# A fused transformer step on one core: weighing the values with the values as stationary operand, in column halves

### What is the reference?

```python
logits = jnp.einsum('bqhgd,bqkhd->bqhgk', qg, k_sel.astype(jnp.float32)) * (HEAD_DIM ** -0.5)
logits = jnp.where(valid[:, :, None, None, :], logits, -jnp.inf)
p = jax.nn.softmax(logits, axis=-1)
o = jnp.einsum('bqhgk,bqkhd->bqhgd', p, v_sel.astype(jnp.float32))
...
a = _rmsnorm(attend(q, k, v, qi, wi, ki), attn_out_g)
r, s_T = _hgrn2(hq, hf, hi, hg, lb, hg_out_g, s0)
mix = jnp.einsum('bte,ed->btd', jnp.concatenate([a, r], axis=-1), w_out)
```

### Which lines change?

The values (128 keys by 64 features) become the stationary operand and the turned weights (128 keys by 128 queries) the moving one; the two heads of a unit go to the two column halves of the array, so that the result has features on the partitions and queries along the row. The slots turn both heads of the same piece, the first through bank 4 and the second through bank 5. The division now goes along the row: VectorE spreads the reciprocals over 64 columns each, TensorE multiplies that with the identity into bank 4, ScalarE copies the product to `spread`, and `out` multiplies by it. GpSimd squares and folds the result, and eight products with a column of ones add up the squares. `hgrn` projects the result as it lies, turns and squares the samples only, and the first half of `w_out` is loaded in the order of the new features.

```diff
...
+            for i in range(NT - 1):
+                at = tile(4 * i)
+                sq = z[:, at, QC:QC + 512]
+                po.wait_ge(s["o"], i + 1)
+                po.tensor_tensor(sq, A[:, at, :], A[:, at, :], ALU.mult).then_inc(s["po"], 1)
+                po.wait_ge(s["po"], 2 * i + 1)
+                po.tensor_tensor(sq[:, 0:256], sq[:, 0:256], sq[:, 256:512], ALU.add).then_inc(s["po"], 1)
+                po.wait_ge(s["po"], 2 * i + 2)
+                po.tensor_tensor(sq[:, 0:P], sq[:, 0:P], sq[:, P:2 * P], ALU.add).then_inc(s["sq"], 1)
...
             def turn(n, q):
 
-                x, c = divmod(q - 2 * first[n], pieces(n))
+                c, x = divmod(q - 2 * first[n], 2)
                 pe.wait_ge(s["e"], 2 * n + x + 1)
                 if q >= 2:
                     pe.wait_ge(s[("pca", "pcd")[q % 2]], q // 2)
+                if n and n % 4 == 0 and q == 2 * first[n]:
+                    pe.wait_ge(s["rbc"], n // 4)
                 for v in range(width(n, c) // P):
                     at = c * 512 + v * P
                     ins = pe.transpose(ps[:, 4 + q % 2, v * P:(v + 1) * P], L[n % 3][:, x, at:at + P], k.ident)
                 ins.then_inc(s["pt"], 1)
 
-            def weigh(n, q):
-                x, c = divmod(q - 2 * first[n], pieces(n))
-                i, h = n // 4, head(n, x)
-                if q == 2 * first[4 * i]:
+            def weigh(n, c):
+
+                m, i, pp = first[n] + c, n // 4, n % 4 // 2
+                if c == 0 and n % 4 == 0:
                     pe.wait_ge(s["ev"], i + 1)
                     if i >= 2:
                         pe.wait_ge(s["o"], i - 1)
-                pe.wait_ge(s[("pca", "pcd")[q % 2]], q // 2 + 1)
+                pe.wait_ge(s["pca"], m + 1)
+                pe.wait_ge(s["pcd"], m + 1)
                 for v in range(width(n, c) // P):
                     u = 4 * c + v
-                    ins = pe.matmul(ps[:, 6 + i % 2, h * HD:(h + 1) * HD], PT[q % 4][:, v, :], z[:, u, VC + (h // 2) * HD:VC + (h // 2 + 1) * HD],
-                                    start=(u == 0), stop=(u == tile(n)))
-                ins.then_inc(s["pv"], 1)
+                    for x in range(2):
+                        kv = VC + (2 * pp + x) * HD
+                        ins = pe.matmul(ps[x * HD:(x + 1) * HD, 6 + i % 2, n % 4 * P:(n % 4 + 1) * P], z[:, u, kv:kv + HD], PT[(2 * m + x) % 4][:, v, :],
+                                        start=(u == 0), stop=(u == tile(n)))
+                ins.then_inc(s["pv"], 2)
+
+            def spread_out(i):
+
+                pe.wait_ge(s["w"], 2 * i + 2)
+                pe.wait_ge(s["pca"], first[4 * i + 4])
+                for a in range(4):
+                    ins = pe.matmul(ps[:, 4, a * P:(a + 1) * P], wide[:, a * P:(a + 1) * P], k.ident, start=True, stop=True)
+                ins.then_inc(s["rb"], 1)
 
...
                     if q:
-                        weigh(owner[q - 2], q - 2)
-                        weigh(owner[q - 1], q - 1)
-            weigh(NU - 1, q)
-            weigh(NU - 1, q + 1)
+                        weigh(*piece[q // 2 - 1])
+                if n % 4 == 3:
+                    spread_out(n // 4)
+            weigh(*piece[-1])
+            pe.wait_ge(s["l"], 2 * first[NU])
+            pe.wait_ge(s["one"], 1)
+            for i in range(NT - 1):
+                pe.wait_ge(s["sq"], i + 1)
+                at = tile(4 * i)
+                ins = pe.matmul(ps[:, 0, at:at + 1], z[:, at, QC:QC + P], ones, start=True, stop=True)
+            ins.then_inc(s["sso"], 1)
 
...
+            def weights(i):
+
+                ve.wait_ge(s["e"], H * i + H)
+                ve.reciprocal(rden[:, H * i:H * i + H], den[:, H * i:H * i + H]).then_inc(s["rd"], 1)
+                ve.wait_ge(s["rd"], i + 1)
+                if i:
+                    ve.wait_ge(s["rb"], i)
+                for pp in range(2):
+                    at = H * i + 4 * pp
+                    ve.tensor_copy(wide[:, pp * 256:(pp + 1) * 256].rearrange("p (g x d) -> p g x d", x=2, d=HD),
+                                   rden[:, at:at + 4].rearrange("p (x g) -> p g x", g=2).unsqueeze(3).broadcast_to([P, 2, 2, HD])).then_inc(s["w"], 1)
+
             def out(i):
-                n = slice(H * i, H * i + H)
-                ve.wait_ge(s["e"], n.stop)
-                ve.reciprocal(rden[:, n], den[:, n]).then_inc(s["rd"], 1)
-                ve.wait_ge(s["rd"], i + 1)
+
+                ve.wait_ge(s["rbc"], i + 1)
                 ve.wait_ge(s["pv"], 2 * first[4 * i + 4])
-                ve.tensor_tensor(A[:, tile(4 * i), :].rearrange("p (h d) -> p h d", d=HD), ps[:, 6 + i % 2, :].rearrange("p (h d) -> p h d", d=HD),
-                                 rden[:, n].unsqueeze(2).broadcast_to([P, H, HD]), ALU.mult).then_inc(s["o"], 1)
-
+                ve.tensor_tensor(A[:, tile(4 * i), :], ps[:, 6 + i % 2, :], spread, ALU.mult).then_inc(s["o"], 1)
+
...
                     turned(n, q + 1)
                     if n % 4 == 0 and n and q == 2 * first[n]:
                         out(n // 4 - 1)
+                    if n % 4 == 3 and q == 2 * first[n]:
+                        weights(n // 4)
             out(NT - 2)
+            ve.wait_ge(s["sso"], 1)
+            ve.tensor_copy(ar.view(k.o_rope, NT - 1), ps[:, 0, 0:NT - 1])
 
...
                     powers(n + 2)
+                if n % 4 == 3:
+                    i = n // 4
+                    act.wait_ge(s["rb"], i + 1)
+                    if i:
+                        act.wait_ge(s["o"], i)
+                    act.activation(spread, ps[:, 4, :], ACT.Copy).then_inc(s["rbc"], 1)
...
-                    sp.dma_start(wa, t["w_out"].rearrange("o (a p) n -> p (o a) n", p=P)[:, 0:4, :]).then_inc(k.s_wo[2], 16)
+                    for x in range(2):
+                        for pp in range(2):
+                            src = t["w_out"][:, 0:512, :].rearrange("o (pp x g d) n -> pp x d (o g) n", pp=2, x=2, g=2)[pp, x]
+                            sp.dma_start(wa[x * HD:(x + 1) * HD, 2 * pp:2 * pp + 2, :], src).then_inc(k.s_wo[2], 16)
...
-            def turn_att(i):
-
-                r = ROWS[i]
-                if i >= 2:
-                    pe.wait_ge(s["at"], i - 1)
-                if i == NPRE:
-                    pe.wait_ge(s["attm"], NQ)
-                    pe.wait_ge(s["trc"], NQ)
-                if i == NT - 1:
...
-                        ins = pe.matmul(ps[0:r, 4 + c, :], turned_to(i)[:, a, 0:r], wa[:, a, c * 512:(c + 1) * 512], start=(a == 0), stop=(a == 3))
+                        ins = pe.matmul(ps[:, 4 + c, :], A[:, i, a * P:(a + 1) * P], wa[:, a, c * 512:(c + 1) * 512], start=(a == 0), stop=(a == 3))
...
-            turn_att(0)
             for i in range(NPRE):
-                if i + 1 < NPRE:
-                    turn_att(i + 1)
                 project_att(i)
...
-            def attention_squares(i):
-                r = ROWS[i]
-                if i:
-                    act.wait_ge(s["ssa"], i)
-                if i == NT - 1:
-                    act.wait_ge(s["ain"], 16)
-                act.activation(sqa[0:r, :], A[0:r, i, :], ACT.Square, accum_out=ssa[0:r, i:i + 1]).then_inc(s["ssa"], 1)
-
-            def columns(i):
-                r = ROWS[i]
-                act.wait_ge(s["pt"], i + 1)
-                if i >= 2:
-                    act.wait_ge(s["pm"], 2 * (i - 1))
-                act.activation(turned_to(i)[:, :, 0:r], ps[:, turned_at(i), :].rearrange("p (a n) -> p a n", n=P)[:, :, 0:r], ACT.Copy).then_inc(s["at"], 1)
...
-                        ve.tensor_scalar(ssa[0:n, a:b], ssa[0:n, a:b], 1.0 / 512, EPS, ALU.mult, ALU.add).then_inc(s["msa"], 1)
+                        ve.tensor_scalar(ssa[0:n, a:b], (pss if m == 0 else ssa[0:n, a:b]), 1.0 / 512, EPS, ALU.mult, ALU.add).then_inc(s["msa"], 1)
...
```

More of the change, by code:

```diff
@@ L467, in obank @@
         return (7, 1, 6)[q % 3]
[L469 to L473, removed]
+    samples = V[:, 4, :].rearrange("p (a n) -> p a n", n=P)
+    pss = ar.view(k.o_rope, NT - 1)
     def staged(n):
@@ L651, in result, with turn_samples @@
                 ins.then_inc(s["o"], 1)
-            def turn_att(i):
-                r = ROWS[i]
-                if i >= 2:
-                    pe.wait_ge(s["at"], i - 1)
-                if i == NPRE:
-                    pe.wait_ge(s["attm"], NQ)
-                    pe.wait_ge(s["trc"], NQ)
-                if i == NT - 1:
-                    pe.wait_ge(s["ain"], 16)
+            def turn_samples():
+                pe.wait_ge(s["attm"], NQ)
+                pe.wait_ge(s["trc"], NQ)
+                pe.wait_ge(s["ain"], 16)
                 for a in range(4):
-                    ins = pe.transpose(ps[:, turned_at(i), a * P:a * P + r], A[0:r, i, a * P:(a + 1) * P], k.ident[0:r, 0:r])
+                    ins = pe.transpose(ps[:, 0, a * P:a * P + NS], A[0:NS, NT - 1, a * P:(a + 1) * P], k.ident[0:NS, 0:NS])
                 ins.then_inc(s["pt"], 1)
             def project_att(i):
```

(73 more changed lines are left out.)

### Where does the old version spend its time?

One profiled execution on the slowest core, in us unless ns is written; L12 is line 12 of the kernel. 1 busy time (PEld: TensorE's weight loads), 2 busy tenths in 40 slices (PEclk: granted clock), 3 DMA queues, 4 the chain that ended last, 5 costly groups with the idle time before them and its releaser, 6 DMA issues. The chain is left out here.

```text
span 1732.0 us, 22547 instructions
## 1 busy us (share of the span) xinstructions
PE 1501.7 (87%) x8428; PEld 788.1 (45%) x8429; DVE 829.8 (48%) x1933; ACT 379.2 (22%) x793; POOL 203.5 (12%) x176
## 2 busy tenths in 40 slices
PE   5998899999999899989779989615999999999960
PEld 3764434556544477765446635312333333333320
DVE  2233579999999754443244818670111111111116
ACT  5013442321111144533253512200000000000002
POOL 0001001100000000011033501000111111111113
PEclk9999999999999999989887999757999999999985
DMA  9112113523333320046663456339899999999825
GB/s 356 55 55 81 50 49 124 177 89 129 135 130 136 117 102 1 2 158 253 267 210 129 130 159 229 127 111 375 266 362 365 356 353 353 352 334 337 269 61 206
DMA packets 133152, 326.96 MB, mean 189 GB/s; under 512 B 15521, under 2 KB 26041, under 8 KB 130426
## 3 DMA queue, kind: packets, MB, share of 16 engines
q1 hardware_dynamic: 116874, 242.61, 39.7%
q0 software_dynamic: 16176, 82.98, 14.6%
HBM read 282.06 MB, written 42.97 MB: 188 GB/s over the span
## 5 line engine op out<-in xcount | busy, mean ns | idle before, releaser
L2730 PE MATMUL banks<-arena 128*64 x1008 | 438.8, 595 | 5.3 <-issue 2.6
L2731 PE MATMUL banks<-arena 128*64 128x512 f32 x1008 | 438.9, 595 | 0.0
L1220 PE MATMUL banks<-arena 128*128 128x512 f32 (+2 forms) x896 | 346.2, 544 | 0.9 <-ACT arena L1349 0.9
L2730 PEld LDWEIGHTS banks<-arena 128*64 128x64 f32 x1008 | 136.7, 137 | 282.6 <-issue 282.6
L1506 DVE TENSOR_SCALAR_CACHE_REDUCE arena<-arena 128x384 uint8<-128x384 f32 (+3 forms) x224 | 246.0, 1141 | 3.4
L1220 PEld LDWEIGHTS banks<-arena 128*128 128x128 f32 x896 | 168.4, 191 | 167.2 <-issue 120.6
L2799 DVE TENSOR_TENSOR arena<-arena,banks 128x256 f32<-128x256 f32 x42 | 15.8, 417 | 263.1 <-PE banks L2731 263.1
L2731 PEld LDWEIGHTS banks<-arena 128*64 128x64 f32 x1008 | 136.6, 137 | 0.0
L2781 ACT ACTIVATE arena<-banks 128x512 f32<-128x512 f32 x21 | 12.5, 597 | 465.9 <-PE banks L2731 465.9
L2810 DVE SCALAR_TENSOR_TENSOR arena<-banks,arena 128x1024 f32<-128x1024 f32 x21 | 27.0, 1284 | 129.5 <-PE banks L2731 129.5
L1781 DVE CUSTOM_DVE_ANT_0 arena<-banks,arena 128x512 f32<-128x512 f32 (+3 forms) x96 | 51.5, 575 | 77.2 <-PE banks L1716 77.1
(11 more groups left out here) (422 smaller groups left out, 1839.2 us busy)
## 6 DMA issues: line engine op xcount, KB each, us to landing
arena<-in_w SPq DMA_DIRECT2D x63, 2048.0 KB, 12.4
arena<-in_ada_w SPq DMA_DIRECT2D x12, 2048.0 KB, 8.6
arena<-in_w_in SPq DMA_DIRECT2D x6, 2048.0 KB, 8.5
arena<-in_ada_final_w SPq DMA_DIRECT2D x4, 2048.0 KB, 8.1
arena<-in_x_prompt SPq DMA_DIRECT2D x4, 1024.0 KB, 8.4
arena<-in_x_prompt SPq DMA_DIRECT2D x8, 512.0 KB, 4.1
tmp_yslot<-arena POOLq DMA_DIRECT2D x8, 512.0 KB, 5.0
tmp_h<-arena POOLq DMA_DIRECT2D x8, 512.0 KB, 3.2
```

What stands on the lines that cost most here:

```text
L1220: ins = pe.matmul(ps[0:m, ring[n] % 2, 0:cols], lhs(a), rhs(a), start=(a == 0), stop=(a == KD - 1))
L2730: pe.matmul(ps[0:HP, bank, :], x[:, 0:HP], Wt[:, bass.ds(at, 1), off:off + width].rearrange("p o a -> p (o a)"), **kw)
L2731: return pe.matmul(ps[HP:P, bank, :], x[:, HP:P], Wt[:, u, off:off + width], **kw)
```

### How fast was the old version?

| what | value |
|---|---|
| time, median of 3 runs | 1730.49 us |
| the profiled execution's own time, and its span | 1733.83 us, 1732.0 us |
| prompt_attention, 596 to 760 us of the span: TensorE, VectorE, ScalarE, GpSimd busy | 155.03, 81.17, 80.63, 2.84 of 164 us |
| granted TensorE clock there, share of full speed | 0.98 |
| hgrn, 889 to 1030 us: TensorE, VectorE, ScalarE, GpSimd busy | 131.69, 73.32, 65.18, 43.47 of 141 us |
| one `turn_att` after hgrn's main loop, start to start of the projection behind it | 994.35 to 994.79 us |
| two slots of the tile with 8 blocks, from one weighing to the one after the next | 617.77 to 625.56 us |

### What did the forecast say?

The prediction took TensorE to bound the prompt attention, with a nearly equal chain through VectorE keeping most of the gain. Its terms, -3 + 13 + 4 - 3 = +11 us, gave 1740 us, range 1724 to 1752 us.

### What happened to the run time?

Run time went up by 1.7%.

The changed kernel takes 1760.93 us (median of 4 runs, 1751.21 to 1762.77), against 1729.16 us for the kernel before in the same runs. The ratio is 1.0166, with a 95% interval of 1.0119 to 1.0213: slower, by 1.2 to 2.1%. Of the four executions of the changed kernel, the one with a mean granted clock of 0.938 took 1751.21 us and the other three, at 0.927 to 0.928, took 1759.31 to 1762.77 us; the profiled one is one of these three. The profiled execution took 1762.55 us, with a span of 1760.8 us, 28.8 us more than the span before.

The account below looks back on a forecast made before the run.

Parts of the forecast that it names:

- The main cause: Prompt attention: halves take about 30 us off TensorE, but a VectorE chain of masks and copy holds slots at 3.76 us.
- The strongest other side: Prompt attention: VectorE's masks and copies slip free, slots follow TensorE's 3.05 us, about 1714 us; chance of faster 0.15.
- The division: Tile boundaries: next turn waits for bank 4 behind two exponentials, 1 to 2.6 us at each of seven, 13 us together.
- The slots: Prompt attention: 0.1 us saved per slot in the widest tile, longer VectorE copies at five to seven blocks; 3 us less.
- The sums of squares: Behind the last prompt attention tile: three GpSimd operations, the sums and a copy add about 4 us.
- HGRN: HGRN stage: transposes and ScalarE copies of about 0.45 us each go, but TensorE stays full; 3 us saved.
- The sum: Whole kernel: -3 + 13 + 4 - 3 = +11 us, for 1740 us, slower by 0.55%.

### Why was the prediction right in its mechanism and wrong in its size?

**The main cause: right.** The changed kernel is slower because a loop through VectorE kept back the time that the halves freed on TensorE, while the new division added 20.4 us. The prediction held that the halves would take some 30 us off TensorE (the weighing of a wide slot went from 1.84 to 1.03 us), and that this loop would keep nearly all of it from the time. In the loop the logits release two masks, the copy of the second turned bank stands behind the masks in VectorE's program, and the next turn waits for the copy. This is what the runs show. With the copy put ahead of the masks and nothing else changed, the kernel took 1731.59 us against 1732.99 us for the kernel before (ratio 0.9997, 0.9983 to 1.0011), so the whole loss of 1.66% was gone, and the stage of the prompt attention went from 189.87 to 159.85 us. The widest slot was reckoned at 3.76 us, though the steps named (3.20 us from the logits to the end of the copy, and 0.5 us of turning) add up to 3.70; it measured 3.90 us with the loop and 3.10 us without it, against 3.89 us before the change. The 0.2 us that the steps lack stand between the end of the copy and the turn (623.71 to 623.85 us) and in the turn itself (0.56 us). The changed kernel also shows that VectorE takes its program in order: the second head was turned by 620.58 us (619.95 + 0.63), and the copy of it began at 623.02 us, as the second mask made way. The Trainium skill says the same in "TensorE: Matmul & The Clock Gate", section "Architectural detail: the array is 16× 32×32, not 1× 128×128" (the queues of ScalarE and VectorE are strictly first in, first out); this trace agrees with it.

**The strongest other side: not taken.** Slots at TensorE's own pace were priced at 3.05 us, with a time of 1714 us. The pace is there once the copy goes first (3.10 us), but the change as made does not have that order; and even with it the kernel took 1731.59 us, in part because the division was dearer than reckoned.

**The division: mis-sized, 13 us against 20.4 us.** The stage without the division took 169.45 us instead of 189.87 us, and without it in the kernel with the copy first 139.44 us instead of 159.85 us, 20.4 us both times. The step that failed is "1 to 2.6 us at each of seven boundaries, 13 us together". It counted that the first turn of the next tile waits for ScalarE, which copies the spread reciprocals only behind two exponentials; it put nothing on the product with the identity and on VectorE's reciprocals ahead of it. In the kernel with the copy first, where the slots leave TensorE little idle time, the products with the identity take 1.16 us a tile by the records, 9.3 us in eight tiles, and TensorE waits 7.1 us for ScalarE's copies and 3.5 us for VectorE's reciprocals, about 20 us together. The groups of that kernel (line 1731 is the product, line 1798 the spreading of the reciprocals):

```profile
L1731 PE MATMUL banks<-arena 128*128 128x128 f32 x64 | 9.3, 288 | 3.5 <-DVE arena L1798 3.5
```

So the wait that was priced at 13 us measured 7.1 us, and what was put at nothing measured 12.8 us. Moving ScalarE's copy ahead of its exponentials took 1.7 us off the stage in the profiles, so its order, on which the prediction put the weight, is the small part there. The times of the whole kernel moved by more (ratios to the kernel before of 0.9997 and 0.9958), and where that lies is open.

**The slots: mis-sized, -3 us against about +2 us.** The slots of the whole stage together were to save 3 us. The stage grew by 25.8 us; less 20.4 us for the division and 3.3 us for the sums at the end, 2.1 us is left for the slots. The worst tile is that of 5 blocks, which went from 20.77 to 28.57 us (from its first turn to that of the next tile), and with the copy first takes 19.49 us. There VectorE copies a head of 512 columns (686 ns) in every second slot, where it had only copied the narrow second pieces (288 ns), so that TensorE waits up to 1.57 us before a turn. The prediction named this growth and put no price of its own on it. It also left out the clock: TensorE's granted clock was 0.88 of full speed in that tile (1.00 before the change) and 0.50 in the last tile (0.99 before).

**The sums of squares: right.** GpSimd's operations, the products and a copy behind the last tile were put at 4 us. From the end of the last multiplication (783.69 us) to the end of VectorE's copy of the sums (787.00 us) it is 3.3 us.

**HGRN: -3 us against +0.4 us, and not settled.** The transposes and the copies of the columns went, but the stage went from 135.77 to 136.17 us. Its first projections now wait for ScalarE's copies of their rows (1.5 us twice). One execution of each does not settle the saving: the same HGRN code took 132.71 to 136.42 us in the profiles of the four variants of the changed kernel, and that of before 136.43 us in the kernel before with the copy first. The prediction also left out that the first half of `w_out` now comes in four loads: GpSimd could scale it 114.1 us into the stage of the sample attention instead of 108.1 us, and was done 2.3 us ahead of HGRN's first product instead of 9.7 us; TensorE waited 8.66 us before that product instead of 6.74 us (6.82 to 7.80 us in the variants).

**The sum** was +11 us, and 31.8 us was measured between the medians, 28.8 us between the two profiled spans. The stage accounts for 25.8 us of it, and the 4 us in stretches that the change does not touch were not traced to a cause; 2 us of it lies in the stretch behind HGRN, which took 706.66 to 708.90 us in other profiles with the same code there. The clock was no term of the sum: the execution of the changed kernel at a mean of 0.938 took 8 to 12 us less than the three at 0.927 to 0.928, so what the clock added is open.

**A reading that did not hold.** The kernel before was read as filling its slots with TensorE's work. Putting the copy first there too took 5.1 us off its stage (ratio of the times 0.9976, 0.9960 to 0.9992). About 1.8 us of that lies ahead of the first tile's second unit, where the two profiles differ in the granted clock (0.62 and 1.00 of full speed) and not in what TensorE waits for. Another 1.5 us lies between the second unit of the tile of 5 blocks and that of the next tile, where three turns took 0.72 us instead of 1.00 us and the wait for the division fell from 1.69 to 1.09 us. So the loop was close behind TensorE already, and at that order the change gains nothing: the stage takes 158.93 us without the change and 159.85 us with it. With the copy first and no division it took 139.44 us, 19.5 us less, where 30 us less the 3.3 us of the sums would be 26.7; where the other 7 us went was not traced.

### What carries over to other kernels?

Before work is taken off the engine that bounds a stage, follow the second-longest chain around one turn of the loop, in the program order of each engine: here it was reckoned at 3.8 us beside a slot of 3.9 us, and 0.8 us of freed time in a slot was worth nothing. An engine that is busy for half of the stage can close such a loop if the result that others wait for stands behind work that nobody needs yet; putting the awaited copy first took 30 us off the stage. Ask also how much of a gain is the order's own: in the kernel before, the same two statements were worth 5.1 us. Price a new step at each tile's end with its own work as well as its wait, and sum it over the tiles: the products with the identity of eight tiles, their copies and their reciprocals took 20 us.

### What did the runs show of the hardware that was not expected?

TensorE's granted clock fell in the changed kernel in the tile where the waits in the loop were longest. The windows view (the stretch and its length, busy us and instructions of TensorE, its weight loads, VectorE, ScalarE and GpSimd, then the granted clock, the share of the transfers and GB/s):

```profile
704.00:707.00 3.00, 1.90 (x11) 0.64 (x9) 1.59 (x5) 1.13 (x3) 0.00 (x0) 1.00 0.00 0
...
708.35:711.70 3.35, 3.35 (x26) 2.88 (x24) 0.83 (x5) 2.03 (x5) 0.00 (x0) 0.57 0.00 0
...
772.68:788.07 15.39, 13.48 (x64) 9.51 (x65) 4.17 (x19) 3.35 (x13) 4.44 (x6) 0.50 0.00 1
```

At 704 to 707 us TensorE is busy for 1.90 of 3 us at full speed (2.4 GHz), and waits 1.57 us for the copy up to 707.47 us. Then the clock is at its lower level (1.2 GHz) for most of 3.35 us, and 16 instructions of the weighing take 1.97 us instead of 1.09 us. The last tile runs at the lower level throughout (0.50); its product with the identity took 2.08 us, and 1.16 us in the kernel with the copy first. Idle time of TensorE was thus followed by slower products. That the loop's waits are what lowered the clock is not shown by a run of its own: with the copy first, where they are gone, the clock still read 0.64 from 707.40 to 711.30 us, behind a wait of 2.09 us for the division. In the stage of the prompt attention TensorE idled for 39.2 us and was busy for 150.68 us, and with the copy first for 20.9 and 138.94 us (busy times from modelled ends, so the 11.7 us is only in part the clock). The Trainium skill names these two levels in "TensorE: Matmul & The Clock Gate", section "What's actually happening"; the windows of the first and last row here read 1.00 and 0.50, which agrees.

In float32, sixteen instructions in column halves with 128 moving columns took 1.03 us. Eight instructions of the whole width, also with 128 moving columns, took 1.09 us (the product with the identity in the kernel with the copy first, 751.60 to 752.69 us): two halves went in the time of one whole. Sixteen of the whole width with only 64 moving columns had taken 1.84 us before, 0.115 us each against 0.136 us with 128: half of the moving columns saved little by itself, and the halves saved more.
